# Replacing the barriers between the passes of a hybrid decoder block by dependencies on overlapping SBUF addresses

**Profiler page.** One profiled execution on the slowest core, in us unless ns is written; L12 is line 12 of the kernel. 1 busy time (PEld: TensorE's weight loads), 2 busy tenths in 40 slices (PEclk: granted clock), 3 DMA queues, 4 the chain that ended last, 5 costly groups with the idle time before them and its releaser, 6 DMA issues.

```text
span 1783.6 us, 39115 instructions; the slowest of 8 cores (1778.2 to 1783.6 us)
## 1 busy us (share of the span) xinstructions
PE 1315.8 (74%) x12498; PEld 882.5 (49%) x12498; DVE 1084.8 (61%) x2738; ACT 802.7 (45%) x1685; POOL 752.3 (42%) x1372
## 2 busy tenths in 40 slices
PE   0699999999999328777888787878773048786762
PEld 0376776776776315555556455655552013232321
DVE  5734434434333357777787777777663237888885
ACT  1244443443443214444354656556563126656663
POOL 7634444444334324434454343332433105545554
PEclk9999999999999769999898989899996569888986
DMA  8400000000000091111010000000001921111110
GB/s 133 83 14 25 14 14 26 13 14 25 2 1 2 1 166 38 37 37 37 25 37 13 25 26 14 25 25 13 2 2 30 204 47 48 51 66 54 63 45 36
DMA packets 34996, 68.33 MB, mean 38 GB/s; under 512 B 3932, under 2 KB 23516, under 8 KB 34792
## 3 DMA queue, kind: packets, MB, share of 16 engines
q1 hardware_dynamic: 16872, 47.44, 8.1%
q0 software_dynamic: 17920, 18.38, 7.4%
HBM read 75.81 MB, written 8.39 MB: 47 GB/s over the span
## 4 chain that ended last, share of the span: by engine, by line
PE 55%; DVE 16%; issue 12%; ACT 8%; POOL 3%; another core or an unknown queue 2%; DMA 2%; DVEq 1%; SPq 1%; ACTq 0%; POOLq 0%
PE bank L700 21%; PE bank L854 13%; PE bank L1408 5%; PE bank L1131 3%; ACT hTB L660 3%; DVE hT L664 2%; PE bank L1439 2%; DVE r2t L1454 1%; PE bank L695 1%; PE bank L885 1%; DVE lnCst L599 1%; DMA pin<-pa 1%; DVE r2t L1451 1%; DVE x_c L1141 1%
## 5 line engine op out<-in xcount | busy, mean ns | idle before, releaser
L700 PE MATMUL bank<-Wssd,hT 128*128 128x512 bf16 (+1 forms) x1280 | 248.0, 338 | 20.1 <-DVE hT L664 9.2
L854 PEld LDWEIGHTS bank<-u_fm,diag 128*128 128x128 bf16 x3968 | 224.8, 97 | 3.8 <-issue 0.5
L854 PE MATMUL bank<-u_fm,diag 128*128 128x128 bf16 x3968 | 226.1, 219 | 0.0
L700 PE MATMUL bank<-Wc,hTB 128*128 128x512 bf16 x800 | 188.9, 382 | 0.0
L700 PEld LDWEIGHTS bank<-Wssd,hT 128*128 128x128 bf16 x1280 | 104.8, 98 | 130.1 <-issue 29.3
L1131 PE MATMUL bank<-xbc_fm,diag 128*128 128x128 bf16 x1408 | 127.3, 242 | 45.0 <-DVE xbc_fm L1080 33.2
L1131 PEld LDWEIGHTS bank<-xbc_fm,diag 128*128 128x128 bf16 x1408 | 110.0, 110 | 54.5 <-issue 53.8
L700 PEld LDWEIGHTS bank<-Wc,hTB 128*128 128x128 bf16 x800 | 72.3, 98 | 91.2 <-issue 17.6
L1139 ACT ACTIVATE th<-bank 128x512 f32<-128x512 f32 (+1 forms) x96 | 53.9, 561 | 135.3 <-PE bank L1134 119.6
L1286 POOL TENSOR_TENSOR S<-S,cdt 128x1024 f32<-128x1024 f32 x31 | 59.7, 1927 | 129.6 <-ACT a L1099 51.8
L906 ACT ACTIVATE sqs<-cv,hclb,hclg 128x128 f32<-128x128 f32 x128 | 62.8, 491 | 107.0 <-DVE cv L913 81.7
(11 more groups left out here) (253 smaller groups left out, 3282.7 us busy)
## 6 DMA issues: line engine op xcount, KB each, us to landing
xin<-xa SPq DMA_DIRECT2D x32, 512.0 KB, 3.5
xinB<-xa SPq DMA_DIRECT2D x17, 512.0 KB, 3.5
xinC<-xa SPq DMA_DIRECT2D x16, 512.0 KB, 3.5
out<-outt SPq DMA_DIRECT2D x16, 512.0 KB, 2.6
Wc<-w_in POOLq DMA_DIRECT2D x6, 1024.0 KB, 17.3
Wssd<-w_in POOLq DMA_DIRECT2D x4, 1024.0 KB, 20.8
Wo<-w_out POOLq DMA_DIRECT2D x2, 2048.0 KB, 41.0
Wg<-w_gate POOLq DMA_DIRECT2D x2, 1024.0 KB, 55.4
```

The costliest lines, as they stand in the source:

```text
L700: fw.op("pe", lambda e, k=k, first=first: e.matmul(PS[bank][:, 0:width], lhsT=hsl(hT, k), rhs=W.get(k, col0, width)[1], start=(first and k ...
L854: fw.op("pe", lambda e, j=j, ct=ct, k=k, bk=bk: e.matmul(PS[bk][:, j * 128:(j + 1) * 128], lhsT=diag31[:, ct, k, :], rhs=u_fm[:, ct, k:k + ...
```

**Timings so far.**

- time, median of 2 runs: 1786.71 us (1786.49 to 1786.92)
- profiled execution: 1784.67 us; span of the slowest core 1783.6 us
- spans of the 8 cores: 1778.2 to 1783.6 us
- PE / DVE / ACT / POOL busy, share of the span: 74% / 61% / 45% / 42%
- q0 (weights, issued by Pool), q1 (issued by SyncE): 18.38 MB, 47.44 MB

**Computes.**

```python
h = layer_norm(x, ln_emb_g, ln_emb_b)
proj = jnp.einsum('bld,de->ble', h, w_in[i])
xs, z, bm, cm, dt_raw, glu, cgate = jnp.split(proj, SPLITS, axis=-1)
# head group 1: causal conv of width 4, chunked SSD scan, gate, RMSNorm -> y_ssm
y = ssd_chunked(xh, dt, a, bm_c, cm_c)
...
# head group 2: GLU, causal depthwise conv of width 31, LayerNorm, swish, gate
u = causal_depthwise_conv(u, conf_conv_w[i], conf_conv_b[i])
u = jax.nn.silu(layer_norm(u, conf_ln_g[i], conf_ln_b[i]))
y_conf = u * jax.nn.silu(cgate)
mix = jnp.concatenate([y_ssm, y_conf], axis=-1)
out = jnp.einsum('ble,ed->bld', mix, w_out[i]) + b_out[i]
h = layer_norm(DEEPNORM_ALPHA * h + out, ln1_g[i], ln1_b[i])
gate = jax.nn.sigmoid(jnp.einsum('bld,de->ble', h, w_ple_gate[i]))
ple = jnp.einsum('blq,qd->bld', p[i], w_ple_proj[i])
h = layer_norm(DEEPNORM_ALPHA * h + gate * ple, ln2_g[i], ln2_b[i])
```

**Change tried.** Each SBUF tile now looks up its address and size when it is made. Against all tiles made earlier, where the bytes overlap, it collects the earlier tile's last writer, its readers and what that tile had itself inherited. Instructions that touch the new tile get these as predecessors; after a first write by a compute engine the set is dropped, while a tile that is only loaded by DMA keeps it. The two barriers between the passes are switched off, so the whole program is recorded and ordered in one schedule. The number of settings that the scheduler tries falls from 12 to 6.

```diff
-SCHED_TRIES = int(_os.environ.get("KTRIES", "12"))
+SCHED_TRIES = int(_os.environ.get("KTRIES", "6"))
+ALIAS_DEPS = bool(int(_os.environ.get("KALIAS", "1")))
...
         tl = Tl(t, nm)
+        try:
+            ml = self.nc.lookup_mloc(t)
+            tl.addr = int(ml.addr)
+            tl.nbytes = int(ml.dims[1])
+        except Exception:
+            tl.addr = None
+            tl.nbytes = 0
+        if ALIAS_DEPS and tl.addr is not None:
+            inh = set()
+            for o in self.sb_tiles:
+                if o.addr is None:
+                    continue
+                if o.addr < tl.addr + tl.nbytes and tl.addr < o.addr + o.nbytes:
+                    if o.last_w is not None:
+                        inh.add(o.last_w)
+                    inh.update(o.readers)
+                    inh.update(o.alias_preds)
+            tl.alias_preds = inh
+        self.sb_tiles.append(tl)
...
     def _deps(self, op):
+        for t in list(op.reads) + list(op.writes):
+            if t.alias_preds:
+                op.preds.update(t.alias_preds)
...
         for t in op.writes:
             t.last_w = op.idx
             t.readers = []
+            if t.alias_preds and op.kind != "ld":
+                t.alias_preds = set()
...
+PASS_BARRIER = bool(int(_os2.environ.get("KPASSBAR", "0")))
...
             pipeline([B_s0, B_s1, B_s2, B_s3], list(range(-1, NCH)))
-            fw.barrier()
+            if PASS_BARRIER:
+                fw.barrier()
...
             pipeline([A_s0, A_s1, A_s2, A_s3], list(range(2 * NCH)))
-            fw.barrier()
+            if PASS_BARRIER:
+                fw.barrier()
```

More of the change, by code:

```diff
@@ L34, in __init__ @@
         self.is_psum = False
+        self.alias_preds = set()
+        self.addr = None
+        self.nbytes = 0
     def __getitem__(self, k):
@@ L133, in __init__ @@
         self.tiles = []
+        self.sb_tiles = []
         self.dma_tiles = []
@@ L162, in _deps @@
     def _deps(self, op):
+        for t in list(op.reads) + list(op.writes):
+            if t.alias_preds:
+                op.preds.update(t.alias_preds)
+        for t in op.writes:
+            if t.alias_preds and not (op.kind == "ld"):
+                pass
         for t in op.reads:
```

**Predicted.** The two hand-overs between passes were taken to bound the kernel: every engine must drain, then the next weights must travel. The terms 28 + 62 = 90 us gave about 1697 us, between 1660 and 1740.

**Outcome.** The edit saved 4.1% of the run time.

The kernel takes 1713.94 us (median) against 1787.22 us before in the same runs: ratio 0.9585, 95% interval 0.9574 to 0.9596, so 73 us less. The profiled execution took 1713.0 us; its slowest core spans 1712.0 us (1699.0 to 1712.0 over the cores). The build also shows that the smaller number of tries is idle: with 6 and with 12 settings the scheduler keeps the same one, the third of both lists.

A forecast was written before the change was run, and what follows sets the result against it.

The forecast's parts named there:

- The second hand-over: From pass A to C: Wo lands near 1380 instead of after the drain, first output projection near 1392, about 62 us won.
- The scaling of Wo: Before the first output projection of pass C: scaling the output weights was estimated at 8 us.
- The first hand-over: From pass B to A: weight and token loads start under B's last convolution; 26 to 31 us won, say 28.
- The step that failed: Both gaps lie on the path that sets the end, so passes A and C shift forward as wholes; sum 90 us.
- The way to a slower kernel: One schedule, fewer tries: early loads or scaling hold engines, worse orders eat 6%, ending near 1800 us; slower at 0.03.
- One reading of the prediction: End of pass A: the last convolution result is read at 1338.06, so both halves of Wo land near 1380.

**Why the prediction was right in direction and 17 us too fast.**

The prediction gave 1697 us (1660 to 1740); 1713.9 us was measured. The main cause of the gain is shown: the weight transfers of the next pass run under the end of the old one. With loads alone free to cross, and all computing held back as by the barriers, the kernel took 1718.2 us, 67.4 us less than the kernel before; with everything free but the weight loads it took 1775.0 us, 10.6 us less.

- **The second hand-over**, from pass A to pass C (the output projection), was put at 62 us (its own places, 1455.7 and 1392, give 64): the output weights Wo would land during A's drain, the time from its last projection to its last write, and the output projection would follow soon after. From A's last projection to the first output projection the way shrank by 62.9 us (129.5 to 66.6), and with this hand-over open alone the kernel took 1727.6 us, 58.0 us less. The size held, the way there did not, so the close agreement is in part luck. Before, C's first product on TensorE waited 41.11 us for Wp, the last weight in the queue, and not for Wo. The two halves of Wo were not in flight together for 41.0 us each; the first was issued at 1312.1 us, after A's last projection, the second at 1330.2, after A's last convolution, and they took 20.5 us each, so the second had landed at 1351. The product started only at 1376.6, because C's preparation and A's drain shared ScalarE's and VectorE's in-order streams.

ScalarE of the changed kernel in A's drain (start us, us, engine, line, instruction):

```profile
1351.43 0.72 ACT L1378 ACTIVATE Wo<-Wo,ngfm 128x512 bf16<-128x512 bf16 x1 [0.27 <-issue]
...
1361.21 0.72 ACT L1378 ACTIVATE Wo<-Wo,ngfm 128x512 bf16<-128x512 bf16 x1 [4.12 <-DVE lnCti L588]
...
1364.58 0.61 ACT L1300 ACTIVATE lq<-yt 128x512 f32<-128x512 f32 x1
...
1371.35 0.70 ACT L1378 ACTIVATE Wo<-Wo,ngfm 128x512 bf16<-128x512 bf16 x1
1371.96 1.52 ACT L1308 ACTIVATE yn<-yt,y 128x512 bf16<-128x512 f32 x2
...
1374.73 1.02 ACT L1316 ACTIVATE YS<-bank 128x1024 bf16<-128x1024 bf16 x1 [0.64 <-PE bank L1313]
1375.65 0.71 ACT L1378 ACTIVATE Wo<-Wo,ngfm 128x512 bf16<-128x512 bf16 x1
```

The scaling of Wo, put at 8 us, is strung out from 1351 to 1376 between A's last steps, one of them behind a 4.12 us wait for VectorE. A's drain is 64.7 us long, against 46.1 before, 45.3 with the barrier behind pass A put back and 48.4 with C's computing held until A's last write. What early computing saved after that write it cost before it. The prediction also left out a bound: pass A's output YS is one tile, and the recorded dependency of every output projection is on its last write, whichever chunk it reads. So however early Wo is ready, the product cannot start before A's drain ends (1375.75 us); it came right behind it, 1.8 to 2.3 us after the start of that write on all eight cores.

- **The first hand-over**, from pass B (the convolution group) to pass A, was put at 28 us, the earlier start of A's first projection. That start did come 32.6 us earlier, but opened alone this hand-over won 13.8 us (1771.8 against 1785.6). This is the term that was mis-sized.
- **The step that failed** is the one that made start times into time won: that passes A and C shift forward as wholes. A's second state update came 64.3 us after its first projection instead of 50.3, and A carried these 14 us to its end, 16.4 us longer; C, from its first output projection on, took 7.5 us longer. With the weights landed, a pass still has to fill its pipeline of chunks, and before, part of that was done while the weights were under way. VectorE began the normalization of A's second chunk 6.7 us before the first projection, and with the change 0.4 us before it; of C's chunks it had begun four by the first output projection, and with the change two. How much of the two losses this makes is not measured.
- **A's late first chunks** are not settled in full. Two more things are there. TensorE's granted clock in the 50 us from the first projection was 0.77 on the slowest core against 0.97 before; among the cores of the changed kernel, those with 0.77 to 0.78 up to the first state update reached it after 39.0 to 39.2 us, those with 0.92 after 35.8 to 36.0 us (before: 30.8 to 32.2 us at 0.91 to 0.95). And the tail of B stands among these chunks: with B finished first and only loads crossing, the first update came after 32.0 to 32.6 us at 0.88 to 0.90. So some 3 us go with the clock and some 3 to 4 with work of B; leaving out the tail of B's last chunk (1705.8 us) did not settle it, since the schedule put the previous chunk's tail in its place. At the second update the same comparison gives 60.7 to 61.0 us (the cores at 0.92), 54.4 to 56.6 us (only loads crossing) and 50.3 to 51.8 us (before), so some 4 us of the 14 go with neither.
- **The way to a slower kernel**, a worse order from one schedule with fewer tries, did not come: the same setting is kept with 6 and with 12 tries, and with the hand-over from A to C open alone pass A reached its last projection after 670.7 us, before after 670.2 us.

One reading of the prediction was early by some 2 us: the convolution matmuls of A's last chunk run to 1340.8 us in the kernel before, not to 1338.06.

The Trainium skill ("Perfetto Trace Analysis", section "Optimization Strategy") says that interleaving the regimes of a kernel, where the most-contended engine changes, may improve performance. The runs here agree for the transfers (67.4 us from loads alone); where both regimes needed ScalarE and VectorE, at A's drain, interleaving gave 66.6 us against 66.3 without it on the slowest cores, and 61.9 against 64.5 in the median of the eight cores.

**What to carry to other kernels.**

When a barrier between passes is replaced by dependencies on overlapping addresses, look first at the loads that may start earlier; letting only loads cross took nine tenths of the gain here. Don't count an earlier first instruction as time won: look at a later, steady event (here the second state update), because the filling of the next pass's pipeline was partly hidden in the old gap. Preparation that runs on the engines that finish the old pass can show up again as a longer drain, as it did here (64.7 us against 46.1). And a dependency on a whole tile keeps the next pass behind that tile's last write, whichever part it reads.

**What the runs showed of the hardware.**

TensorE's granted clock differed at the start of pass A in a way that had not been expected. Windows of the kernel before and of the changed one, the gap and the 50 us after it (us, busy us and count of PE, PEld, DVE, ACT, POOL, granted clock, DMA share, GB/s):

```profile
598.00:656.00 58.00, 2.16 (x16) 1.64 (x16) 25.81 (x59) 5.40 (x10) 19.97 (x29) 0.53 0.57 85
656.00:706.00 50.00, 42.10 (x395) 26.63 (x396) 38.01 (x130) 21.14 (x40) 17.78 (x49) 0.97 0.38 83
```

```profile
598.40:623.40 25.00, 1.24 (x11) 0.84 (x11) 16.46 (x33) 1.46 (x2) 5.96 (x12) 0.54 0.41 71
623.40:673.40 50.00, 40.25 (x307) 26.77 (x308) 36.48 (x119) 19.28 (x39) 16.74 (x40) 0.77 0.11 33
```

In the gap, with PE nearly idle, the clock stands near the lower level (1.2 GHz) in both (0.53 and 0.54). After it the kernel before runs its next 50 us near the upper level (2.4 GHz); the changed one, by its 0.77, spends nearly half of them at the lower one (an estimate from the mean of the two levels), with PE busy 40 of 50 us, and four convolution matmuls there take 0.63 us where they took 0.39. This is no slow start that lasts: on this core the clock was 0.97 from 630 to 635 us, 0.64 from 655 to 660 us and 1.00 from 660 to 665 us. Nor does a longer rest alone bring the upper level: with the weight loads held, the gap was 55 us (598.0 to 653.3 us, clock 0.57) and the next 50 us ran at 0.84, though there PE also waited twice for weights (3.4 and 3.8 us). Cores of one run differ (0.77 to 0.88 in these 50 us with the change). What sets this is open.

The two halves of Wo show what sharing can cost a transfer: issued 1.3 us apart with the other weights behind them they took 32.7 and 49.3 us to land, issued 18 us apart 19.7 and 21.3 us.

```profile
L445 POOL DMA_DIRECT2D Wo<-w_out x2: 1162/1202/1243, 1374.9 to 1376.2; - x2
DMA to landing us min/median/max: 32.7/41.0/49.3
```

```profile
L477 POOL DMA_DIRECT2D Wo<-w_out x2: 1202/1217/1232, 1312.1 to 1330.2; - x2
DMA to landing us min/median/max: 19.7/20.5/21.3
```

The Trainium skill ("Trainium Kernel Development and Optimization", section "Key Constraints") says that DMAs issued from the SP, ACT and POOL queues all run on the same 16 DMA engines and interleave. These landings agree, and so does a constant of 512 KB that SyncE loads (g2bc): issued right behind Pool's weights it took 19.1 us to land before, and 7.5 us with the change, when the weights no longer went out all at once.
